# A two-layer trunk on one core: residual and output projections from feature-major to token-major

**Profile.** One profiled execution on the slowest core, in us unless ns is written; L12 is line 12 of the kernel. 1 busy time (PEld: TensorE's weight loads), 2 busy tenths in 40 slices (PEclk: granted clock), 3 DMA queues, 4 the chain that ended last, 5 costly groups with the idle time before them and its releaser, 6 DMA issues.

```text
span 1025.6 us, 13203 instructions
## 1 busy us (share of the span) xinstructions
PE 993.0 (97%) x4646; PEld 818.8 (80%) x4646; DVE 398.8 (39%) x580; ACT 349.7 (34%) x564; POOL 447.3 (44%) x206
## 2 busy tenths in 40 slices
PE   8798999999999999999999989999999999999996
PEld 5677788888888888888877877888888888888885
DVE  7497634321321231133418964343123113213335
ACT  4646544222231222223336654432223222222331
POOL 6534143544344344344373423444434434443451
PEclk9899999999999999999999989999999999999998
DMA  7321132332232223222342111323222232322202
GB/s 254 124 83 62 42 103 82 103 107 99 84 113 90 95 89 105 100 83 81 108 142 83 66 62 62 103 82 109 97 84 100 102 102 82 106 98 85 100 21 82
DMA packets 30573, 96.90 MB, mean 94 GB/s; under 512 B 4544, under 2 KB 6720, under 8 KB 30528
## 3 DMA queue, kind: packets, MB, share of 16 engines
q1 hardware_dynamic: 28416, 93.20, 27.1%
q10 hardware_dynamic: 2112, 3.11, 1.0%
HBM read 94.20 MB, written 2.10 MB: 94 GB/s over the span
## 4 chain that ended last, share of the span: by engine, by line
PE 86%; DVE 7%; ACT 3%; issue 2%; DMA 1%; ACTq 0%; DVEq 0%
PE bank L375 27%; PE bank L377 27%; PE bank L376 27%; DVE pp L938 1%; ACT band L667 1%; PE bank L432 1%; PE bank L433 1%; DVE gv L968 1%; PE bank L434 1%; DMA xt<-x_in 1%; PE bank L541 1%; DVE gv L954 1%; PE bank L517 1%; DVE band L1163 1%; PE bank L483 1%
## 5 line engine op out<-in xcount | busy, mean ns | idle before, releaser
L317 POOL TENSOR_TENSOR wlo<-raw,whi 128x1024 fp32r<-128x1024 f32 (+1 forms) x178 | 423.7, 2382 | 542.3 <-ACT whi L613 541.3
L375 PE MATMUL bank<-xhi,wlo 128*128 128x512 f32 x672 | 264.1, 393 | 0.0
L377 PE MATMUL bank<-xlo,whi 128*128 128x512 f32 x672 | 261.7, 389 | 0.0
L376 PE MATMUL bank<-xhi,whi 128*128 128x512 f32 x672 | 261.6, 389 | 0.0
L375 PE MATMUL bank<-ahi,wlo 128*128 128x512 f32 (+1 forms) x656 | 252.0, 384 | 0.0
L376 PE MATMUL bank<-ahi,whi 128*128 128x512 f32 (+1 forms) x656 | 251.8, 384 | 0.0
L377 PE MATMUL bank<-alo,whi 128*128 128x512 f32 (+1 forms) x656 | 251.8, 384 | 0.0
L613 ACT ACTIVATE whi<-raw 128x1024 fp32r<-128x1024 f32 x166 | 174.7, 1055 | 207.3 <-PE bank L377 198.9
L1077 DVE TENSOR_TENSOR xt<-bank,xt 128x512 f32<-128x512 f32 x78 | 53.9, 692 | 279.2 <-PE bank L377 279.2
L375 PEld LDWEIGHTS bank<-xhi,wlo 128*128 128x128 f32 x672 | 126.2, 188 | 26.9 <-POOL wlo L317 0.5
L377 PEld LDWEIGHTS bank<-xlo,whi 128*128 128x128 f32 x672 | 126.2, 188 | 26.4
(11 more groups left out here) (113 smaller groups left out, 547.9 us busy)
## 6 DMA issues: line engine op xcount, KB each, us to landing
raw<-weights_in SPq DMA_DIRECT2D x170, 512.0 KB, 3.3
xt<-x_in ACTq DMA_DIRECT2D x3, 512.0 KB, 12.3
raw<-weights_in SPq DMA_DIRECT2D x4, 256.0 KB, 2.9
out_t<-band SPq DMA_DIRECT2D x7, 128.0 KB, 2.6
out_t<-band SPq DMA_DIRECT2D x3, 256.0 KB, 2.6
xt<-x_in ACTq DMA_DIRECT2D x2, 256.0 KB, 3.8
wst<-ws_in SPq DMA_DIRECT2D x2, 256.0 KB, 8.8
bsb<-bs_in SPq DMA_DIRECT2D x4, 128.0 KB, 9.1
```

The source lines that it names most:

```text
L317: pool.tensor_tensor(wlo[:, slot, cols], raw[:, slot, cols], whi[:, slot, cols], ALU.subtract) \
L375: pe.matmul(o, wlo[:, s, wc], hi[:, kc, tokens], start=(kc == order[0]), stop=False)
L376: pe.matmul(o, whi[:, s, wc], hi[:, kc, tokens], start=False, stop=False)
L377: mm = pe.matmul(o, whi[:, s, wc], lo[:, kc, tokens], start=False, stop=(kc == order[-1]))
```

**Starting point.**

| what | value |
| --- | --- |
| time, median of 3 runs | 1029.07 us (1028.62 to 1029.42) |
| profiled execution: its span | 1025.6 us |
| TensorE busy | 993.0 us, 97% of the span, 4646 matmuls |
| VectorE busy | 398.8 us, 39% |
| ScalarE busy | 349.7 us, 34% |
| GpSimd busy | 447.3 us, 44% |
| DMA | 96.9 MB, mean 94 GB/s |

**Task.**

```python
def reference(x, ...):
    for l in range(2):
        h = rms_norm(x, norm_mix[l])
        proj = h @ w_in[l]                      # q 512, k 128, v 128, u 512, gv 512 columns
        u, gv = gelu(...), gelu(...)
        att = window_attention(q, k, v, sinks[l])       # 8 heads, chunks of 64, window 128
        sgu = spatial_gating(u, gv, w_s[l], b_s[l])     # 8 groups, 128 x 128 position mixing
        x = x + concatenate([att, sgu]) @ w_o[l]
        h = rms_norm(x, norm_ffn[l])
        x = x + square(relu(h @ w_up[l])) @ w_down[l]   # 1024 -> 4096 -> 1024
    return rms_norm(x, norm_final)              # rms_norm: x * rsqrt(mean(x*x) + 1e-6) * g
```

**Change tried.** The residual `xt` lies token-major, four tiles of 128 tokens by 1024 features. The output projection of the mixer and each down projection of a quarter are computed in two halves of 512 output columns: `halves` goes over four pairs of chunks and, within a pair, over the four token tiles, with the activations stationary and the weights moving, into four banks at once. The norm is computed whole, per token tile, behind the second half: ScalarE squares the 1024 columns with an accumulated sum and takes the root, VectorE inverts it and multiplies by scale and gain (`normed`), TensorE turns the tile by eight transposes (`turn`), ScalarE copies it into `xhi` and VectorE makes `xlo`. The statistics and spread matmuls and the scaling behind the projections go away. Of the first three up blocks after a norm the tokens of the first two tiles are computed ahead of the rest. The last norm works per tile and the output is stored token-major. All loops over layers and quarters are written out instead of run by the hardware. The host's arrangement of `w_o`, `w_down`, `x` and the output follows. The diff, cut to its core:

```diff
-        xt = sb("xt", [P, KC, SEQ])
+        xt = sb("xt", [P, NT, D])
...
-                for m in range(KC):
-                    pos = WO_POS + m
-                    bank_free(l, fm_of(pos))
-                    products(pos, l, 0, ahi, alo, mixed if m == 0 else None, order=(4, 5, 6, 0, 1, 2, 3, 7))
...
-                        pos = MLP_POS + PER_QUARTER - 1
-                        products(pos, l, q, ahi, alo, tokens=slice(0, HALF), to=bank[4], done=half_done)
-                        mlp_group(q, pos, ahi, alo, tokens=slice(HALF, SEQ))
-                pe.wait_ge(sumsq_steps, (2 * l + 1) * (KC - 1) + (KC - 1))
-                pe.matmul(bank[4][:, :], ones[:, :], sumsq[:, :], start=True, stop=True).then_inc(stat_filled, 1)
...
+            def turn(norm, t):
+                l = norm // 2
+                pe.wait_ge(xn_ready, norm * NT + t + 1)
+                if t >= 2:
+                    pe.wait_ge(xlo_ready, norm * 8 + (t - 2) * 2 + 2)
+                elif norm % 2:
+                    pe.wait_ge(x_added, added(l, 0, 0, 2 * t + 1))
+                elif norm:
+                    pe.wait_ge(x_added, added(l - 1, QUARTERS, 0, 2 * t + 1))
+                for b in range(2):
+                    for c in range(4):
+                        mm = pe.transpose(turn_bank(l, t, b)[:, tok(c)], xn(t)[:, tok(4 * b + c)], ident[:, :])
+                    mm.then_inc(turned, 1)
...
+            def halves(l, stage, h, pairs, pos, hi, lo, before_chunk=None):
+                for g in range(4):
+                    n = nth(l, pos(h, g))
+                    wait_low(pe, n)
+                    for t in range(NT):
+                        for b in range(2):
+                            kc = pairs[g][b]
+                            if before_chunk is not None and t == 0:
+                                before_chunk(kc)
+                            mm = three(bank(l, h_bank(stage, h) + t)[:, :], hi[:, kc, :], lo[:, kc, :], n,
+                                       slice(b * 512, (b + 1) * 512), tok(t), g == 0 and b == 0, g == 3 and b == 1, True)
+                        if g == 3 and t < NT - 1:
+                            mm.then_inc(tile_done, 1)
+                    mm.then_inc(w_used, 1)
+            def h_bank(stage, h):
+                return 4 * h if stage == 0 else 4 - 4 * h
...
+            def up(l, q, m, tokens=slice(0, SEQ)):
+                o = bank(l, 4 + m if m < 4 else m - 4)
+                if tokens.start == 0:
+                    if q == 0:
+                        pe.wait_ge(xlo_ready, (2 * l + 1) * 8 + tokens.stop // P * 2)
+                        if m < 4:
+                            pe.wait_ge(x_added, added(l, 0, 1, m))
+                    else:
+                        pe.wait_ge(x_added, added(l, q, m // 4, m % 4))
+                elif q == 0:
+                    pe.wait_ge(xlo_ready, (2 * l + 1) * 8 + 8)
+                return columns(o, nth(l, up_pos(q, m)), xhi, xlo, tokens)
...
+            for l in range(DEPTH):
+                if l == 0:
+                    turn(0, 0)
+                    turn(0, 1)
+                    gate_values(0, 0, (0, 1))
+                    turn(0, 2)
+                    gate_values(0, 1, (0, 1))
+                    gate_values(0, 0, (2,))
+                    turn(0, 3)
+                    gate_values(0, 1, (2,))
+                else:
+                    gate_values(l, 0, (0, 1, 2))
+                    gate_values(l, 1, (0, 1))
+                    turn(2 * l, 3)
+                    gate_values(l, 1, (2,))
+                for s4 in range(2, 4):
+                    gate_values(l, s4, (0, 1, 2))
+                for s4 in range(4):
+                    gate_values(l, s4, (3,))
...
+                pe.wait_ge(gelu_ready, l * 8 + 8)
+                halves(l, 0, 0, MIX_PAIRS, wo_pos, ahi, alo, mixed)
+                pe.wait_ge(att_lo, l * 4 + 4)
+                halves(l, 0, 1, MIX_PAIRS, wo_pos, ahi, alo)
+                for t in range(NT - 1):
+                    turn(2 * l + 1, t)
+                early, late = slice(0, HALF), slice(HALF, SEQ)
+                up(l, 0, 0, early)
+                up(l, 0, 1, early)
+                turn(2 * l + 1, 3)
+                up(l, 0, 2, early)
+                for m in range(3):
+                    up(l, 0, m, late).then_inc(w_used, 1)
+                for q in range(QUARTERS):
+                    for m in range(3 if q == 0 else 0, KC):
+                        up(l, q, m).then_inc(w_used, 1)
+                    pos = lambda h, g: down_pos(q, h, g)
+                    pe.wait_ge(relu_ready, l * (QUARTERS * KC) + q * KC + 4)
+                    halves(l, 1 + q, 0, PLAIN_PAIRS, pos, ahi, alo, ready_hidden(l, q))
+                    pe.wait_ge(relu_ready, l * (QUARTERS * KC) + q * KC + KC)
+                    halves(l, 1 + q, 1, PLAIN_PAIRS, pos, ahi, alo)
+                if l < DEPTH - 1:
+                    for t in range(NT - 1):
+                        turn(2 * l + 2, t)
...
+            def squares(norm, t):
+                i = norm * NT + t
+                if norm == 0:
+                    act.wait_ge(x_landed[t], 16)
+                elif norm % 2:
+                    act.wait_ge(x_added, added(norm // 2, 0, 1, t))
+                else:
+                    act.wait_ge(x_added, added(norm // 2 - 1, QUARTERS, 1, t))
+                act.activation(gv[:, 2:4, :].rearrange("p a k -> p (a k)"), xt[:, t, :], ACT.Square,
+                               accum_out=ss[:, i:i + 1]).then_inc(summed, 1)
+                act.wait_ge(summed, i + 1)
+                act.activation(rt[:, i:i + 1], ss[:, i:i + 1], ACT.Sqrt, scale=1.0 / D, bias=eps[:, 0:1]) \
+                    .then_inc(root_ready, 1)
+            def turned_high(norm, t):
+                l = norm // 2
+                for b in range(2):
+                    act.wait_ge(turned, norm * 8 + t * 2 + b + 1)
+                    act.copy(xhi[:, 4 * b:4 * b + 4, tok(t)],
+                             turn_bank(l, t, b)[:, :].rearrange("p (c k) -> p c k", c=4)).then_inc(xhi_ready, 1)
...
+            squares(0, 0)
+            squares(0, 1)
+            high(0)
+            turned_high(0, 0)
+            turned_high(0, 1)
+            squares(0, 2)
+            high(1)
+            squares(0, 3)
+            turned_high(0, 2)
+            high(2)
+            turned_high(0, 3)
+            high(3)
...
+                act.activation(root[:, :], eps[:, 0:1], ACT.Sqrt)
+                for g in range(4):
+                    hi(wo_pos(1, g))
+                def close_half(norm, first):
+                    for t in range(NT):
+                        if t and norm < NORMS - 1:
+                            turned_high(norm, t - 1)
+                        squares(norm, t)
+                        if t == 2 and first is not None:
+                            high(first)
+                            high(first + 1)
+                    if first is not None:
+                        high(first + 2)
+                        high(first + 3)
+                        turned_high(norm, NT - 1)
+                close_half(2 * l + 1, nth(l, up_pos(0, 0)))
...
-                for m in range(KC):
-                    residual(0, WO_POS + m, m)
-                    ffn_low(m)
-                    add_square(2 * l + 1, m)
-                    dve.wait_ge(group_done, l * PER_LAYER + q * PER_QUARTER + (pos + 1 + CREDIT))
-                    dve.tensor_tensor(z[:, m % 2, :], bank[bank_of(fm_of(pos))][:, :], rbc[:, :], ALU.mult) \
-                        .then_inc(evicted, 1)
-                    if low_before is not None:
-                        hidden_low(q, low_before)
-                    dve.wait_ge(evicted, l * FM_PER_LAYER + q * PER_QUARTER + (fm_of(pos) + 1 + CREDIT))
-                    dve.scalar_tensor_tensor(pp[:, m % 2, :], z[:, m % 2, :], 0.0, z[:, m % 2, :],
-                                             ALU.max, ALU.mult).then_inc(hid_ready, 1)
...
+            def close(norm, t):
+                i = norm * NT + t
+                dve.wait_ge(root_ready, i + 1)
+                dve.reciprocal(rr[:, i:i + 1], rt[:, i:i + 1]).then_inc(r_ready, 1)
+                dve.wait_ge(gain_landed, 16 * (norm + 1))
+                dve.wait_ge(r_ready, i + 1)
+            def normed(norm, t):
+                i = norm * NT + t
+                close(norm, t)
+                if t >= 2:
+                    dve.wait_ge(turned, norm * 8 + (t - 2) * 2 + 2)
+                dve.scalar_tensor_tensor(xn(t), xt[:, t, :], rr[:, i:i + 1], gbc[:, :], ALU.mult, ALU.mult) \
+                    .then_inc(xn_ready, 1)
+            def turned_low(norm, t):
+                l = norm // 2
+                for b in range(2):
+                    dve.wait_ge(xhi_ready, norm * 8 + t * 2 + b + 1)
+                    dve.tensor_tensor(xlo[:, 4 * b:4 * b + 4, tok(t)],
+                                      turn_bank(l, t, b)[:, :].rearrange("p (c k) -> p c k", c=4),
```

(158 more changed lines are left out.)

960 lines of the change are left out of this document (365 added, 595 removed).

**Predicted.** TensorE was taken to bound the kernel, its MLP products unchanged in number. Seams of about 50 us, less some 8, 1.5 and about 4 us back, plus 1 us at the tail, summed to +38: 1066 us, range 1046 to 1082.

**After the run.** Change in run time: +2.2%.

The changed kernel takes 1051.22 us (median of 4 runs, 1050.84 to 1052.80) against 1029.24 us for the kernel before (median of 4): the ratio is 1.0215, with a 95% interval of 1.0201 to 1.0230. It is 22 us slower.

A forecast was written before the change was run, and what follows sets the result against it.

The forecast's parts named there:

- three seams: Two before the MLP, one between the layers: TensorE waits for the norm behind the half, about 50 us in all.
- The wait itself: At a seam: the first projection stands behind the third tile's transposes and its weights' split, 13 us after the half.
- the 3 to 5 us more a seam: Behind the wait: the fourth tile's transposes, half-width products and a lower clock add 3 to 5 us.
- The strict round of a tile: At a seam: VectorE and ScalarE take a tile's norm steps in strict order, about 5.5 us a tile.
- The step that failed: Attention stage: about 4 us come back where the scaling passes fall away.
- Some 8 us: Statistics and spread matmuls and halved last chunks: some 8 us come back, an estimate.
- 1.5 us at the old seam: At the seam of the kernel before: 1.5 us come back.
- Start and tail: Kernel's start and end: about even, plus 1 us because the tail is again a serial chain.
- The rival of a faster kernel: Moving-weight products nearer 0.213 than 0.227 us and tile chains under 6 us a seam: about 1018 us; faster 0.11.

**Why the prediction came out as it did.**

The direction, the main cause and the range held: 1066 us were forecast, with a range of 1046 to 1082 and slower at 0.86; 1051.2 us were measured. Of the forecast +37 us, 22 came, and three terms of the sum were off, partly against each other.

**Main cause: the norm now stands whole behind a half of the output columns, and TensorE waits for it at three seams, two before the MLP and one between the layers.** The prediction said that no projection can start until the tiles have both halves, and put the first projection 13 us behind the half. In the trace it is 12.9 us at the first seam, from the half's last product at 156.68 us to the first up product at 169.57 us, for three tiles that went one after the other at 4.76 and 5.59 us; at the other two it is 12.0 and 12.9 us. Leaving out the three inner norms, with all else of the change kept, took the time to 1007.5 us (0.9796 of the kernel before), so the seams cost 42.9 us. About half of that is TensorE waiting for the scaled tile (22.0 us); most of the rest is the transposes themselves. That the seams were a matter of order and not of work alone was shown by a run that changed the order of the tiles on ScalarE and VectorE and split two weight blocks ahead, with all work kept: it took 1033.7 us, 1.0048 of the kernel before instead of 1.0215, and the seam fell from 12.9 to 6.7 us. How much of this is the order of the tiles and how much the earlier split was not timed apart.

**The seams were sized a little high: about 50 us forecast, 42.9 measured.** The wait itself was sized right (13 us forecast; 12.9, 12.0 and 12.9 us measured); the 3 to 5 us more a seam, for the fourth tile, the half-width products and the lower clock, were not all there: the stage behind the seam took 1.6, 3.4 and 2.9 us more than before. Of the clock's part only 3.3 us could be had back: with TensorE kept busy in the pauses the granted clock stayed at 1.00, but the first product then waited 1.22 us for its weights instead of 0.34. The strict round of a tile was put at 5.5 us; it took 4.76 us at full clock and 5.59 us at the lower one.

**The step that failed: the attention stage was to give back about 4 us, and it gave 19.** It was priced by the scaling passes that fall away; what TensorE waited for behind them was not in the sum. From the K projection to the attention's value product the kernel took 76.9 us before and 67.4 us after, in each of the two layers; TensorE's idle time there went from 5.84 to 0.04 us in the second. The passes stood in VectorE's and ScalarE's queues ahead of the steps that TensorE waits for: the probabilities' copies came after the second block's GELU, and TensorE paused 4.11 us before the position mixing, which then took 6.22 us for 64 matmuls, most of it at a granted clock of 0.50, against 3.71 us after the change. So one late step cost its wait and 2.5 us of slower matmuls behind it, and both went. With only GELU's inputs copied from PSUM to SBUF first again, the kernel took 1.0349 of the kernel before, and 12.4 of the 19 us were back in that stage. They came back in part at other places: the wait before the mixing was only 1.34 us there and the mixing took 3.71 us, so that these copies were the whole cause of the 4.11 us is not shown. The GELU pass also became shorter with the change: with both inputs in SBUF it took 1389 ns on average (0.69 us alone, 1.51 to 2.88 us beside a subtraction of GpSimd), and 685 ns with one in PSUM. The other 6.6 us were not isolated; 2.5 us a layer fall between the K projection and the first scores, where the kernel before has the spread matmuls (about 0.8 us) and a wait of up to 1.5 us for the scaled queries.

**The rest, and some luck.** Some 8 us were forecast to come back for the dropped statistics, spread and halved chunks, beside the attention stage, and 1.5 us at the old seam; the 8 us were an estimate with no row behind it. In the trace of the kernel before the statistics and spread matmuls hold TensorE for about 2.1 us a layer (0.81, 0.81 and 0.45 us, from the starts of the products around them). With the inner norms left out, the stages other than attention, start and tail were together only 1.3 us shorter than in the kernel before. So these 9.5 us were sized about 8 us too high, and that took back half of the 15 us that the attention stage was sized too low: the total came as near as it did in part by luck. In all 13.5 us were forecast to come back, against about 21. Start and tail were called about even, plus 1 us, and came to +1.4 us. The rival of a faster kernel (moving weights at less than 0.227 us a product) did not occur: two plain quarters take 174.10 us in both kernels, with 769 matmuls recorded in each.

**The clock and the ports.** Eight transposes took 1.07 us when products ran right up to them, 1.97 us behind a pause of 3.70 us, and 1.09 us again with products put into the pause; the granted clock was 1.00 from 157 to 160 us, 0.50 from 161 to 170 us, and 1.00 throughout with the products in the pauses. The Trainium skill, "TensorE: Matmul & The Clock Gate", section "Part 1: The HAM clock gate", has TensorE at one of two levels, 1.2 or 2.4 GHz, the lower one the default and activity releasing it. The trace agrees with that: 0.50 and 1.00 are these two levels, and the lower one came in a pause. In the run with the copies one GELU pass began at 627.77 us, while GpSimd's subtraction ran from 627.30 to 629.68 us, and took 2.46 us; so it was with eight of the 16 passes, which took 1.51 to 2.88 us, while the eight with no subtraction beside them took 0.68 to 0.69 us. Without the copies all 16 took 0.67 to 0.69 us, eight of them beside such subtractions. The Trainium skill, "SBUF — State Buffer", section "SBUF: two separate sides", says that VectorE and GpSimd share one pair of SBUF ports as an exclusive lock, which a VectorE instruction with two SBUF inputs and a GpSimd instruction that reads SBUF take from each other. The trace agrees with that: the pass ended 0.55 us behind the subtraction, at 630.23 us, and so did each of the eight.

**What to carry to other kernels.**

When a norm moves from behind a projection to in front of it, price the seam as one tile's round through all engines times the tiles that the next stage needs first, and look at the engines' program order: a square or an add of the next tile that stands behind the copies of this one turns a pipeline into a chain (12.9 us here, 6.7 us with the order changed and two weight blocks split ahead). When passes go from a queue, do not price them by their own length only: look for the wait on the busiest engine that stood behind that queue, and for the clock behind that wait. And check the plain stretches first: here two quarters of 174.10 us in both kernels settled at once that moving weights, bank order and loop form cost nothing there.

**What the runs showed of the hardware.**

Products with the activations stationary and the weights moving run at the same distance as the other way round, 0.227 us for 512 columns, also when the bank changes every six products. Up products of 256 columns run 0.12 us apart, so a half costs 0.007 us more than half of a whole one. Behind pauses of 3.62 and 3.70 us eight transposes took 1.97 us, behind one of 2.15 us 1.42 us, behind pauses of 0.92 to 0.98 us 1.09 us; but behind one of 3.69 us, at the seam between the layers, they took only 1.22 us, and the granted clock was 1.00 from 515 to 525 us, up to the end of that pause at 524.95 us. And a VectorE pass over 128x512 with both inputs in SBUF took 0.69 us by itself and 1.51 to 2.88 us where GpSimd was subtracting beside it, ending 0.55 us behind the subtraction each time; with its second input in PSUM it took 0.69 us beside the same subtractions.
